# A hybrid decoder step on eight cores: own slots for two low parts, an earlier state load, and twelve attention items at another place in the queue

## The chip, the cores and the metric

The kernel runs on all 8 cores of one Trainium2 chip, two dies of four cores. Each core computes an eighth of the tokens; there is no exchange between cores. The time is the device time in microseconds (us) of the slowest core. Engines: PE is TensorE's matmul part and PEld its weight loads, DVE is VectorE, ACT is ScalarE, POOL is GpSimd, SP is SyncE, which issues most DMAs.

## The reference

One layer of a decoder trunk over 1024 prompt tokens and 8 sample tokens, each sample with its own cache and retention state.

```python
hn = rms_norm(x, norm_mix)
rq, rk, rv, rg, aq, ak, av, gr, ga = split(hn @ w_in)     # 1024 -> 7424 columns
ro, ret_s1 = retention(rq, rk, rv, ret_s0)                # 4 heads, 128 keys, 256 values
ro = group_norm(ro) * silu(rg)
# 12 attention heads of 64: three groups (window, dilation) = (128,1), (512,4), (2048,16)
ao = merge_by_denominators(attention(aq, ak, av))         # 4 heads of 64 are left
merged = sigmoid(gr) * (ro @ w_ret_branch) + sigmoid(ga) * (ao @ w_att_branch)
x = x + merged @ w_out
gate, up = split(rms_norm(x, norm_ffn) @ w_gate_up)       # 1024 -> 2 x 2816
x = x + (silu(gate) * up) @ w_down
y = rms_norm(x, norm_final)
```

The outputs are y, the retention states of prompt and samples (the sample's is the old state times a decay plus a key-value product), and the new key and value rows of each attention group.

## The kernel before

**Tokens.** A core owns the 128 prompt tokens congruent to its number modulo 8 and one sample token (held twice, so that a moving operand has 130 columns); `own` also holds 128 tokens of a partner residue, 258 columns in all. All 1024 tokens lie transposed in `xt`, as a high part and a low part whose sum is the exact value.

**Panels.** All weights pass as 144 panels of [128, 8 x 128], 512 KB each, in one fixed order. The numbers matter: 0-1 keys of group 0 (N_K0), 2-3 its values (N_V0), 4-5 its queries (N_Q0), 6-7 keys and 8-9 values of group 1 (N_K1, N_V1), 10-11 and 12-13 queries of groups 1 and 2, 14-15 keys and 16-17 values of group 2 (N_K2, N_V2), 18-21 retention queries (N_RQ), 22-25 retention keys (N_RK), 26-33 and 34-41 gates, 42-49 retention values (N_RV), 50-57 gates, 58-65 and 66-67 the branches, 68-75 the output projection, 76-119 gate and up, 120-143 down.

**Slots.** `ring_plan` (L98) gives each panel a slot of SBUF. The first eight slots are a ring; later stages add slots as other buffers die. SyncE walks the panels in order (`panel`, L472): for each it waits until the slot's previous panel has been used, then issues the DMA. One wait holds up all panels behind it.

**Units.** Most panels are an *own unit*: 8 accumulated fp32 products (16 matmul instructions) on the core's own tokens, written to one of two PSUM halves `own_ps` and evicted by VectorE (L1168, L1534). Panels 0-1 and 22-25 are *full units* over all 1024 tokens: weights and tokens are split into high and low parts, and per eighth of the contraction (a step k) nine matmuls run (L578). ScalarE makes the high part of a panel (`high`, L899); VectorE makes the low part (`low`, L1158 through L1153) from the raw panel and writes it over the raw panel, in the same slot. Panels 2-3 are `values0` (L606): 192 matmuls of 256 columns. The sample token's value for group 0 is a VectorE product of the raw panels with one column (`sample_values`, L1184 to L1198), so it stands ahead of `low(2)` and `low(3)` in VectorE's queue. Behind them come the reciprocal root of the own tokens and `sample_rstd`, for which ScalarE waits before it copies the first keys out of PSUM (`tokens_out`, L912 to L919); their PSUM is what `values0` writes to.

**Tasks.** Smaller pieces are placed behind a given step of a given panel (`PLACED`, L136; `STEP_AT`, L145). All engines walk the panels in order and run their share of a task at that place, so a task's place sets its rank in the queues of TensorE, VectorE and ScalarE alike. Tasks use two PSUM halves `task_ps` in turn. The 12 attention items (3 groups x 4 heads) have three tasks each: `scores` (TensorE, L635 to L650; then VectorE adds the distance penalty and finds the maximum, L1244 to L1249; then ScalarE the exponentials, L958), `turn` (TensorE transposes the probabilities, L658; ScalarE copies them to `prob_t`, L966) and `values` (TensorE, L675 to L681; VectorE copies the output, L1254). A step s of the items runs values(s-2), scores(s) and turn(s-1). In the kernel before, scores 0 and 1 and turn 0 stand behind panels 19 to 21, and the rest inside the retention keys 22 to 24: at step k = 0, 2, 4, 6 values and scores, at k = 1, 3, 5, 7 a turn. Within a panel n VectorE does first a due `low`, then tasks at steps below the last, then the eviction of unit n, then the tasks behind the last step; ScalarE does `high` first as well. The high parts of retention keys 22 to 25 are due at panels 19 to 22.

**Retention and state.** Each retention key head gives decay-weighted products with the queries (`decay_a`, `decay_b`, `key_rows`), then eight loads of tokens are split and mixed with them (L823), then the retention values follow. Behind panel 44 `sample_ret` (L787 to L790) multiplies the sample's query with the old state `s_state`, 512 KB, which GpSimd's queue loads once the mixing of the tokens has ended (L1133).

Of the kernel before, what the change touches and what calls it, by code (L numbers as in the profile page):

```python
# [38 lines left out]
HEADS, DK, DV = 4, 128, 256  # L39
# [38 lines left out]
N_K0, N_V0, N_Q0, N_K1, N_V1, N_Q1, N_Q2, N_K2, N_V2 = 0, 2, 4, 6, 8, 10, 12, 14, 16  # L78
# [14 lines left out]
FREED, ONCE, TOKENS, LATE = range(8, 12), range(12, 16), range(16, 20), range(20, 25)  # L93
# [4 lines left out]
def ring_plan():  # L98

    queue, slots, before, use = list(range(RING)), [], [], []  # L100
    last, count = [-1] * N_SLOTS, [0] * N_SLOTS
    for n in range(PANELS):
        for first, more in ((FIRST_FREED, FREED), (FIRST_ONCE, ONCE), (FIRST_TOKENS, TOKENS), (FIRST_LATE, LATE)):
            if n == first:
                queue = list(more) + queue
        i = queue.pop(0)
        if i not in ONCE:
            queue.append(i)
        count[i] += 1
        slots.append(i)  # L110
        before.append(last[i])
        use.append(count[i])
        last[i] = n
    return slots, before, use
# [30 lines left out]
STEP_AT = [((19, LAST), None), ((20, LAST), (21, LAST))]  # L145
STEP_AT += [((N_RK + h, 2 * x), (N_RK + h, 2 * x + 1)) for h in range(HEADS - 1) for x in range(4)]
# [9 lines left out]
TASK = {}  # L156
# [88 lines left out]
def build(nc, a, out):  # L245
    ctx = ExitStack()
    with ctx:
# [50 lines left out]
        s_state = at(R1 + 44192, "s_state", [HEADS, DV])  # L298
# [55 lines left out]
        prob_t = at(R4 + 13440, "prob_t", [384])  # L354

# [51 lines left out]
        def lo_of(n):  # L407
            return w_lo[:, SLOT[n]]
# [62 lines left out]
        def _(sy):  # L471
            def panel(n):  # L472

                if BEFORE[n] >= 0:
                    panel_done(sy, BEFORE[n])
                if n == FIRST_FREED:

                    panel_done(sy, N_RG - 1)
# [45 lines left out]
        def _(pe):  # L524
# [81 lines left out]
            def values0():  # L606
# [3 lines left out]
                h, l = SPLITS.index(N_V0) % HI, SLOT[N_V0]  # L610
# [485 lines left out]
        def _(gp):  # L1096
# [31 lines left out]

            gp.wait_ge(big_done, B_U + 1)
# [3 lines left out]
            gp.dma_start(s_state[:], a["state"]).then_inc(late_loaded["state_loaded"], 16)  # L1133
# [15 lines left out]
        def _(dve):  # L1149
# [33 lines left out]
            def sample_values():  # L1183
# [14 lines left out]
                dve.wait_ge(v0_summed, 2)  # L1198
# [16 lines left out]
            sample_values()  # L1215
# [13 lines left out]
            for k in range(1, KT):  # L1229
                dve.wait_ge(x_squared, k + 1)  # L1230
                if k > 1:
                    dve.wait_ge(x_summed, k - 1)
                dve.tensor_tensor(sq_sum[:], sq_sum[:], sq_x[:, k % 2, :], ALU.add).then_inc(x_summed, 1)

# [497 lines left out]
```

## Time and profile before

| | us |
|---|---|
| median of 3 runs | 475.46 (475.2 to 476.16) |
| the profiled execution | 476.2 |
| its span, from first to last instruction of core 5 | 474.4 |
| spans of cores 0 to 7 | 456.1, 472.4, 474.1, 459.9, 466.4, 474.4, 474.2, 460.5 |
| HBM traffic over the span | 188 GB/s, 87.27 MB read |

The profile is a page on the slowest core, and a trace that can be asked for waits, for a timeline of each engine and for busy time by stretch. A row of a timeline is: start, length, engine, line of the kernel, operation, output<-inputs, shape, count; in brackets the idle time ahead of it and who ended it. Matmuls overlap, so a row's length can reach a little into the next row. The granted clock of TensorE (PEclk) is 1.00 at 2.4 GHz and 0.50 at 1.2 GHz.

### The profile page before, as it was taken

Reading aid. Unit: us, or ns where it says so; the run is one execution under the profiler, and the core shown is the slowest. Engines: PE = TensorE matmul, PEld = TensorE weight load, DVE = VectorE, ACT = ScalarE, POOL = GpSimd, SP = SyncE. Lnnn points to the kernel's source line nnn. Section 1 sums busy time; section 2 is a strip of 40 time slices with the busy share of each in tenths; the row PEclk is TensorE's granted clock in tenths of the full one; section 3 lists DMA queues with packets and bytes.
Section 4 is the critical chain, followed back from the end, with each engine's and each line's share of the span. In section 5 each row is a group of like instructions: output and inputs, shape, how many; then the busy total and the mean of one; then the engine's idle time right before and its main releaser. Section 6 shows DMA issues by size and latency. Waiting matters only on the chain.

```text
span 474.4 us, 8248 instructions; the slowest of 8 cores (456.1 to 474.4 us)
## 1 busy us (share of the span) xinstructions
PE 442.7 (93%) x3466; PEld 423.2 (89%) x3466; DVE 166.1 (35%) x447; ACT 102.9 (22%) x213; POOL 18.2 (4%) x27
## 2 busy tenths in 40 slices
PE   5993999998999999988999699999999999999995
PEld 2983999997889999988999699889999999999994
DVE  1569611115433423655100115565332222221002
ACT  2583403004323222520231002120220100010000
POOL 0000103003000000000000202000000000000000
PEclk9897999999899999998999969999999999999999
DMA  5883107599410127399970797767988888876001
GB/s 182 316 317 98 60 1 183 170 245 259 103 46 26 46 69 203 94 288 321 334 252 1 216 296 238 236 211 203 318 281 293 289 299 281 268 261 216 1 0 46
DMA packets 25428, 89.76 MB, mean 189 GB/s; under 512 B 3100, under 2 KB 3392, under 8 KB 25264
## 3 DMA queue, kind: packets, MB, share of 16 engines
q1 hardware_dynamic: 23728, 84.45, 56.6%
q0 software_dynamic: 1376, 4.49, 3.6%
q8 instruction: 28, 0.46, 0.4%
q10 hardware_dynamic: 288, 0.30, 0.2%
q14 instruction: 8, 0.07, 0.1%
HBM read 87.27 MB, written 1.95 MB: 188 GB/s over the span
## 4 chain that ended last, share of the span: by engine, by line
PE 79%; DVE 8%; DMA 7%; ACT 2%; issue 2%; SPq 1%; DVEq 0%; ACTq 0%
PE own_ps L558 46%; PE big_ps L823 7%; PE big_ps L578 7%; DMA own<-in_x_own 4%; PE own_ps L578 3%; DMA s_state<-in_state 2%; PE big_ps L620 2%; PE big_ps L621 2%; PE big_ps L622 2%; DMA tok_raw<-in_x_tok 2%; PE task_ps L710 2%; PE task_ps L697 1%; SPq L499 1%; DVE v_part L1193 1%; DVE xt L1162 1%
## 5 line engine op out<-in xcount | busy, mean ns | idle before, releaser
L558 PE MATMUL own_ps<-own,w_raw 128*128 128x130 f32 (+1 forms) x416 | 55.9, 292 | 0.8 <-DVE gate_g L1168 0.5
L558 PEld LDWEIGHTS own_ps<-own,w_raw 128*128 128x128 f32 x416 | 52.4, 190 | 3.9 <-issue 2.1
L578 PE MATMUL big_ps<-xt,w_hi 128*128 128x342 f32 x192 | 50.5, 345 | 4.7 <-ACT xt L903 4.3
L578 PEld LDWEIGHTS big_ps<-xt,w_hi 128*128 128x128 f32 x192 | 33.0, 196 | 8.4 <-ACT xt L903 5.1
L1174 DVE TENSOR_TENSOR gate_up<-own_ps,rstd 128x130 f32<-128x130 f32 x44 | 12.9, 294 | 56.5 <-PE own_ps L558 56.4
L578 PE MATMUL own_ps<-xt,w_hi 128*128 128x342 f32 x96 | 31.4, 327 | 0.0
L558 PE MATMUL own_ps<-hn,w_raw 128*128 128x130 f32 x256 | 29.0, 274 | 0.0
L558 PEld LDWEIGHTS own_ps<-hn,w_raw 128*128 128x128 f32 x256 | 28.8, 190 | 0.0
L620 PE MATMUL big_ps<-w_hi,xt 128*128 128x256 f32 x64 | 19.1, 298 | 7.6 <-ACT k L918 7.6
L578 PE MATMUL big_ps<-xt,w_lo 128*128 128x342 f32 x96 | 23.5, 326 | 0.0
L823 PE MATMUL big_ps<-mix_hi,tok_lo 128*128 128x512 f32 (+3 forms) x64 | 21.6, 338 | 0.0
L823 PE MATMUL big_ps<-mix_lo,tok_hi 128*128 128x512 f32 (+3 forms) x64 | 21.6, 338 | 0.0
L1088 ACT ACTIVATE gate_up<-gate_up 128x130 f32<-128x130 f32 x22 | 6.9, 312 | 67.6 <-DVE gate_up L1174 67.6
L823 PE MATMUL big_ps<-mix_hi,tok_hi 128*128 128x512 f32 (+3 forms) x64 | 21.3, 333 | 0.0
L1509 DVE TENSOR_TENSOR x<-x,own_ps 128x130 f32<-128x130 f32 x16 | 4.7, 291 | 46.1 <-PE own_ps L558 46.1
L558 PE MATMUL own_ps<-own,w_freed 128*128 128x130 f32 x128 | 16.9, 289 | 3.6 <-DVE gate_r L1168 3.4
L620 PEld LDWEIGHTS big_ps<-w_hi,xt 128*128 128x128 f32 x64 | 13.0, 203 | 7.8 <-issue 7.8
L558 PEld LDWEIGHTS own_ps<-own,w_freed 128*128 128x128 f32 x128 | 16.0, 202 | 4.1 <-issue 2.5
L558 PE MATMUL own_ps<-mixed,w_raw 128*128 128x146 f32 x128 | 19.4, 317 | 0.0
L558 PEld LDWEIGHTS own_ps<-mixed,w_raw 128*128 128x128 f32 x128 | 18.9, 217 | 0.0
L558 PE MATMUL own_ps<-hn,w_tokens 128*128 128x130 f32 x160 | 18.8, 275 | 0.1
L621 PE MATMUL big_ps<-w_lo,xt 128*128 128x256 f32 x64 | 18.8, 294 | 0.0
(251 smaller groups left out, 802.2 us busy)
## 6 DMA issues: line engine op xcount, KB each, us to landing
w_raw<-in_w_all SPq DMA_DIRECT2D x62, 512.0 KB, 5.7
w_freed<-in_w_all SPq DMA_DIRECT2D x22, 512.0 KB, 6.1
w_tokens<-in_w_all SPq DMA_DIRECT2D x19, 512.0 KB, 5.3
w_late<-in_w_all SPq DMA_DIRECT2D x19, 512.0 KB, 5.0
x_raw<-in_x_all SPq DMA_DIRECT2D x8, 513.0 KB, 15.8
w_raw<-in_w_qk SPq DMA_DIRECT2D x8, 512.0 KB, 6.1
tok_raw<-in_x_tok SPq DMA_DIRECT2D x8, 512.0 KB, 8.2
w_once<-in_w_all SPq DMA_DIRECT2D x4, 512.0 KB, 13.2
```

The costliest lines, as they stand in the source:

```text
L499: sy.dma_start(x_raw[:, k, :], a["x_all"][k]).then_inc(x_loaded[k], 16)
L558: mm = pe.matmul(ps[:, 0:m.shape[1]], w[:, k, :], m, start=first and k == 0, stop=last and k == nk - 1)
L578: mm = pe.matmul(dst[:, 0:PART], w[:, k, :], x[:, k, PART * part:PART * part + PART], start=start, stop=stop)
L620: pe.matmul(dst, xt_hi[:, k, t], w_hi[:, h:h + 2, k, :], start=k == 0, stop=False)
L621: pe.matmul(dst, xt_hi[:, k, t], w_lo[:, l:l + 2, k, :], start=False, stop=False)
L622: mm = pe.matmul(dst, xt_lo[:, k, t], w_hi[:, h:h + 2, k, :], start=False, stop=k == KT - 1)
L697: mm = pe.matmul(ps[:, c:c + piece.shape[1]], lhs, piece, start=start, stop=stop)
L710: mm = pe.matmul(ps[:, c:c + Q_N[kt]], k_ret[:, P * kt:P * kt + P], q_ret[:, h, PER_TILE * kt:P], start=True, stop=True)
L823: mm = pe.matmul(dst, tok[:, kt, c], mix[:, block], start=kt == 0 and x == 0, stop=kt == TILES - 1 and x == 2)
L1088: act.activation(gate_up[:, f % 2, 1, :], gate_up[:, f % 2, 0, :], ACT.Silu).then_inc(gate_silu, 1)
L1162: dve.scalar_tensor_tensor(out=xt_lo[:, k, :], in0=x_raw[:, k, :], scalar=gains[:, 0, k:k + 1], in1=xt_hi[:, k, :].bitcast(F32), op0=ALU.m ...
L1174: dve.tensor_tensor(dst, ps[:, 0:T], factor, ALU.mult).then_inc(own_free[u % 2], 1)
```

## The change

1. Slots 4 and 5 are taken out of the first ring. The low parts of panels 2 and 3 are written there instead of over their raw panels. The two slots join the ring at panel 8, and SyncE waits there until `values0` has ended. By this, panels 4 and 5 lie in slots 6 and 7, and panels 6 and 7 in slots 0 and 1, so that they wait for panels 0 and 1 to be used; from panel 12 on each waits for the panel eight ahead or so, as before.
2. `sample_values` moves on VectorE from ahead of the low parts to behind the sums of squares.
3. The old state gets other bytes, shared with `prob_t`, and its load moves on GpSimd's queue from behind the mixing of the tokens to behind the last load of a decay table. It waits for the last of the 12 items' values.
4. The items' steps 0 to 13 stand behind the last step of panels 8 to 21; each has values, scores and turn together. None is left in the retention keys.

```diff
--- before.py
+++ after.py
@@ -90,17 +90,18 @@
 SPLITS = [N_K0, N_K0 + 1, N_V0, N_V0 + 1] + [N_RK + h for h in range(HEADS)]
 
 
-FREED, ONCE, TOKENS, LATE = range(8, 12), range(12, 16), range(16, 20), range(20, 25)
+LOW, FREED, ONCE, TOKENS, LATE = range(4, 6), range(8, 12), range(12, 16), range(16, 20), range(20, 25)
+FIRST_LOW = N_V1
 FIRST_FREED, FIRST_ONCE, FIRST_TOKENS, FIRST_LATE = N_RG + RING, N_RG + RING + 4, N_RV + 12, N_RV + 16
 N_SLOTS = LATE[-1] + 1
 
 
 def ring_plan():
 
-    queue, slots, before, use = list(range(RING)), [], [], []
+    queue, slots, before, use = [i for i in range(RING) if i not in LOW], [], [], []
     last, count = [-1] * N_SLOTS, [0] * N_SLOTS
     for n in range(PANELS):
-        for first, more in ((FIRST_FREED, FREED), (FIRST_ONCE, ONCE), (FIRST_TOKENS, TOKENS), (FIRST_LATE, LATE)):
+        for first, more in ((FIRST_LOW, LOW), (FIRST_FREED, FREED), (FIRST_ONCE, ONCE), (FIRST_TOKENS, TOKENS), (FIRST_LATE, LATE)):
             if n == first:
                 queue = list(more) + queue
         i = queue.pop(0)
@@ -142,8 +143,7 @@
           (N_GU, LAST): ["norm2"], (N_DOWN + KT * 3 - 1, LAST): ["norm_final"]}
 
 
-STEP_AT = [((19, LAST), None), ((20, LAST), (21, LAST))]
-STEP_AT += [((N_RK + h, 2 * x), (N_RK + h, 2 * x + 1)) for h in range(HEADS - 1) for x in range(4)]
+STEP_AT = [((N_V1 + s, LAST), (N_V1 + s, LAST)) for s in range(ITEMS + 2)]
 for _s, (_first, _second) in enumerate(STEP_AT):
     _list = PLACED.setdefault(_first, [])
     _list += [f"{_k}{_s - _d}" for _d, _k in ((2, "values"), (0, "scores")) if 0 <= _s - _d < ITEMS]
@@ -295,7 +295,6 @@
         rog = at(R1 + 17152, "rog", [KT, T])
         merged_f = at(R1 + 27552, "merged_f", [KT, T])
         x2 = at(R1 + 40032, "x2", [KT, T])
-        s_state = at(R1 + 44192, "s_state", [HEADS, DV])
         diag = at(R1 + 48288, "diag", [2 * HEADS, P])
         s_next = at(R1 + 52384, "s_next", [HEADS, DV])
         s_row = at(R1 + 56480, "s_row", [AH * SK])
@@ -352,6 +351,7 @@
         x_rstd = at(R4 + 9280, "x_rstd", [SEQ])
         gate_g = at(R4 + 9280, "gate_g", [KT, T])
         prob_t = at(R4 + 13440, "prob_t", [384])
+        s_state = at(R4 + 13440, "s_state", [HEADS, DV])
 
 
         own_ps = ctx.enter_context(nc.psum_tensor("own_ps", [P, 2, 512], F32))
@@ -405,7 +405,7 @@
                     return buf[:, i - first, 0:TILES_IN[n]]
 
         def lo_of(n):
-            return w_lo[:, SLOT[n]]
+            return w_lo[:, LOW[n - N_V0] if n in (N_V0, N_V0 + 1) else SLOT[n]]
 
         def hi_of(n):
             return w_hi[:, SPLITS.index(n) % HI]
@@ -473,6 +473,9 @@
 
                 if BEFORE[n] >= 0:
                     panel_done(sy, BEFORE[n])
+                if n == FIRST_LOW:
+
+                    sy.wait_ge(big_done, B_V0 + 2)
                 if n == FIRST_FREED:
 
                     panel_done(sy, N_RG - 1)
@@ -607,7 +610,7 @@
 
                 hi, lo = weights(N_V0)
                 weights(N_V0 + 1)
-                h, l = SPLITS.index(N_V0) % HI, SLOT[N_V0]
+                h, l = SPLITS.index(N_V0) % HI, LOW[0]
                 for b in range(2):
                     ps = big_slot(B_V0 + b)
                     for q in range(4):
@@ -1126,11 +1129,12 @@
                 gp.wait_ge(dec_ready, 2 * (h - 1) + 1)
                 load_decay(h)
 
+            gp.wait_ge(task_done, TASK[f"values{ITEMS - 1}"] + 1)
+            gp.dma_start(s_state[:], a["state"]).then_inc(late_loaded["state_loaded"], 16)
             gp.wait_ge(big_done, B_U + 1)
             gp.tensor_copy(mixed[:, :, :, P:T], own[:, :, P:T].unsqueeze(2).to_broadcast([P, KT, HEADS, 2])).then_inc(sample_mixed, 1)
 
             gp.wait_ge(big_done, B_U + KT)
-            gp.dma_start(s_state[:], a["state"]).then_inc(late_loaded["state_loaded"], 16)
             gp.dma_start(s_keys[:], a["s_keys"]).then_inc(late_loaded["keys_loaded"], 16)
             gp.dma_start(s_row[0:1, :], a["c_sample"]).then_inc(late_loaded["bias_loaded"], 16)
             gp.dma_start(s_vals[:], a["s_vals"]).then_inc(late_loaded["vals_loaded"], 16)
@@ -1195,7 +1199,6 @@
                             if k < KT - 1:
                                 step(ins)
                     ins.then_inc(v0_summed, 1)
-                dve.wait_ge(v0_summed, 2)
 
             dve.memset(warm[:], 0.0).then_inc(warm_set, 1)
             low_piece(0, slice(0, EARLY_K))
@@ -1212,7 +1215,6 @@
                     dve.tensor_tensor(own_sq[:], xo_sq[:, 0, :], xo_sq[:, 1, :], ALU.add).then_inc(own_summed, 1)
                     step(dve.tensor_tensor(x_sample[:], own[:, :, P], gains[:, 0, :], ALU.mult))
                     step.settle()
-            sample_values()
             low(2)
             low(3)
             task_read(dve, "own_sum")
@@ -1231,6 +1233,7 @@
                 if k > 1:
                     dve.wait_ge(x_summed, k - 1)
                 dve.tensor_tensor(sq_sum[:], sq_sum[:], sq_x[:, k % 2, :], ALU.add).then_inc(x_summed, 1)
+            sample_values()
 
             def best(i):
 
```

## Rows read from the trace of the kernel before

**Rows 1.** The page, part 1: busy us (share of the span), instructions.

```profile
PE 442.7 (93%) x3466; PEld 423.2 (89%) x3466; DVE 166.1 (35%) x447; ACT 102.9 (22%) x213; POOL 18.2 (4%) x27
```

**Rows 2.** Spans of the cores: us from first to last instruction, mean granted clock.

```profile
core 5: 474.4 us, clock 0.969
```

**Rows 3.** Waits of PE, core 5: waited for: total us, times, longest.

```profile
PE big_ps L620 <- ACT k L918: 7.6, 1, 7.6
...
PE task_ps L787 <- DMA s_state<-in_state: 4.3, 1, 4.3
...
PE task_ps L675 <- ACT prob_t L966: 1.8, 1, 1.8
```

**Rows 4.** Windows, core 5: busy by engine, then PEclk, DMA share, GB/s.

```profile
44.90:49.00 4.10, 4.10 (x19) 4.10 (x20) 3.96 (x7) 2.02 (x3) 0.00 (x0) 0.51 0.00 0
120.00:124.00 4.00, 4.00 (x22) 3.40 (x22) 2.75 (x6) 0.73 (x3) 0.00 (x0) 0.57 0.96 250
272.00:276.00 4.00, 4.00 (x19) 4.00 (x20) 0.24 (x2) 0.00 (x0) 0.00 (x0) 0.50 1.02 277
276.00:290.00 14.00, 14.00 (x97) 14.00 (x96) 2.44 (x8) 2.40 (x3) 0.00 (x0) 0.82 0.91 290
```

**Rows 5.** Timeline, DVE, 22 to 76 us: start, us, operation, [idle before].

```profile
33.31 0.28 DVE L1190 TENSOR_SCALAR v_part<-w_raw,x_sample 128x128 f32<-128x128 f32 x1
...
39.24 2.36 DVE L1153 TENSOR_TENSOR w_lo<-w_raw,w_hi 128x1024 fp32r<-128x1024 f32 x2
...
53.73 2.56 DVE L1233 TENSOR_TENSOR sq_sum<-sq_sum,sq_x 128x1024 f32<-128x1024 f32 x2 [0.51 <-DVE sq_sum L1233]
```

**Rows 6.** Timeline, ACT, 20 to 76 us.

```profile
35.69 1.99 ACT L910 ACTIVATE sq_x<-x_raw 128x1024 f32<-128x1024 f32 x2
43.51 0.26 ACT L915 ACTIVATE s_kv<-own_ps,sample_rstd 128x2 f32<-128x2 f32 x1 [5.83 <-DVE sample_rstd L1221]
```

**Rows 7.** Timeline, PE of core 2, 214 to 222 us.

```profile
216.95 2.02 PE L558 MATMUL own_ps<-own,w_freed 128*128 128x130 f32 x16 [2.58 <-DVE gate_r L1168]
```

**Rows 8.** Timeline, PE, 66 to 123 us, the own units 5 to 10.

```profile
75.67 17.68 PE L558 MATMUL own_ps<-own,w_raw 128*128 128x130 f32 x96
```

**Rows 9.** Chain that ended last, 0 to 474 us: start, us, what.

```profile
261.60 9.84 DMA s_state<-in_state
```

**Rows 10.** Timeline, POOL, 0 to 300 us.

```profile
76.79 4.66 POOL L1115 TENSOR_TENSOR k<-k,x_rstd 128x1024 f32<-128x1024 f32 x2 [20.88 <-ACT x_rstd L981]
```

**Rows 11.** Timeline, DVE, 100 to 190 us, the items.

```profile
118.73 1.23 DVE L1153 TENSOR_TENSOR w_lo<-w_raw,w_hi 128x1024 fp32r<-128x1024 f32 x1 [1.72 <-ACT w_hi L899]
...
127.30 0.62 DVE L1244 SCALAR_TENSOR_TENSOR score<-dist,consts,task_ps 128x384 f32<-128x384 f32 x1 [0.59 <-PE task_ps L645]
...
141.40 0.48 DVE L1244 SCALAR_TENSOR_TENSOR score<-dist,consts,task_ps 128x256 f32<-128x256 f32 x1 [0.35 <-PE task_ps L648]
...
160.41 0.35 DVE L1244 SCALAR_TENSOR_TENSOR score<-dist,consts,task_ps 128x128 f32<-128x128 f32 x1
```

**Rows 12.** Timeline, ACT, 72 to 190 us, the items.

```profile
118.61 0.47 ACT L966 ACTIVATE prob_t<-task_ps 128x384 f32<-128x384 f32 x1
118.98 1.05 ACT L899 ACTIVATE w_hi<-w_raw 128x1024 fp32r<-128x1024 f32 x1
...
129.34 0.47 ACT L966 ACTIVATE prob_t<-task_ps 128x384 f32<-128x384 f32 x1
...
143.24 0.39 ACT L966 ACTIVATE prob_t<-task_ps 128x256 f32<-128x256 f32 x1
...
161.61 0.19 ACT L958 ACTIVATION_READ_ACCUMULATOR prob<-score,neg_max 128x1 f32 x1
```

**Rows 13.** Timeline, PE, 66 to 123 us, the first items.

```profile
113.58 2.05 PE L558 MATMUL own_ps<-own,w_raw 128*128 128x130 f32 x16
115.47 0.49 PE L658 MATMUL task_ps<-consts,prob 128*128 128x128 f32 x3
...
119.22 0.82 PE L675 MATMUL task_ps<-v,prob_t 128*32 128x64 f32 x22 [1.84 <-ACT prob_t L966]
```

## The prediction

> **What bounds the kernel.** I first read the engine shares: TensorE works 93% of the span, every other engine under 36% [rows 1]. So the end moves only by what TensorE waits for, or by the clock at which it runs; work that moves from one place in its queue to another is worth nothing by itself. Then the spans of the cores: the time is that of the slowest, core 5 [rows 2], and the table above has three more within 2 us of it, so a gain has to reach all four. Then TensorE's own waits on core 5 [rows 3]: 7.6 us ahead of the first values, 4.3 us for the old state, 1.8 us for the first transposed probabilities. The reader should see that these three lie exactly where the diff edits. Last the granted clock [rows 4]: it is 0.51, 0.57 and 0.50 just behind those three waits and 0.82 for 14 us more behind the last. 0.5 is 1.2 GHz, 1.00 is 2.4 GHz. A wait here costs its length and then half of each microsecond at the low level.
>
> **A, the start.** Before the first values TensorE waits for ScalarE's copies of the first keys, which frees their PSUM; ScalarE waits for VectorE's sample_rstd. On VectorE the sample's value products start at 33.31 and the low parts at 39.24 [rows 5]: 5.93 us of work that nobody needs until the end of the values stand in front. The low parts had to wait for them only because they overwrite the raw weights. With their own slots they start at 33.3 instead; their high parts were ready by then (ScalarE was at its squares at 35.69 [rows 6]). rstd is then ready about 5.9 us earlier, at 37.5. ScalarE's three squares end at 35.69 + 1.99 = 37.7, so the copies that started at 43.51 start at 37.7 [rows 6]: a gain of 5.8 us, and squares, not VectorE, are late next. The wait of 7.6 shrinks to 1.8 us. Every core's values wait is of this kind, since all its links are engine work.
> The clock: 4.1 us at 0.51 behind the 7.6 us wait cost 2.0 us [rows 4]. Behind 1.8 us it may or may not fall: behind 1.8 us it fell on core 5 [rows 3, 4], behind 2.58 us on core 2 the next unit took its full-speed 2.02 us [rows 7]. I count 0 for the slowest core, bounds 0 and 2.0.
> The products themselves now follow the sums of squares. Those ended at 53.73 + 2.56 = 56.3 [rows 5]; 5.8 earlier is 50.5, and the products end 5.9 us behind, near 56.4. They are needed where the values end, 4 us ahead of the unit at 75.67 [rows 8], now near 66. Cover 9 us: cost 0. Without the cover they would cost what is left of 5.9.
> On the sync queue, key panels 6 and 7 now wait for the first keys to end, and value panels 8 and 9 for the end of the first values. In before, the six units 5 to 10 took 17.68 us from 75.67 [rows 8]; two have 1.8, the four with 258 columns (17.68 - 3.6) / 4 = 3.5 each. So panel 8 is wanted at 75.67 + 1.8 + 7.0 = 84.5, some 13 us behind the end of the values. A load of this size on the chain took 9.84 us [rows 9], in a fuller queue. All panels behind them on the sync queue wait with them, but none of those could start before that moment either. Cost 0. The first scores need GpSimd's scaling of the keys: 76.79 + 4.66 = 81.5, and their new place opens at 84.5 + 3.5 = 88 [rows 8, 10]: 0 again.
>
> **B, the items.** Twelve items of scores, turn and values leave the retention keys, where steps of 9 matmuls stood between them, and go one behind each of the own units 8 to 21. TensorE executes the same instructions, so what changes is who is late. Removed: the 1.8 us wait and the 4 us at clock 0.57 behind it (4.0 x 0.43 = 1.7 us) [rows 3, 4], 3.5 us.
> Added: in gap s TensorE runs values(s-2), scores(s), turn(s-1), then one unit, then values(s-1), which needs ScalarE's copy of turn(s-1). That copy is queued behind the exponentials of item s, and these behind VectorE's maximum of item s. The chain from the end of scores(s), by width: 384: score start 127.30 to copy end 129.34 + 0.47 = 129.81, 2.51 us; 256: 141.40 to 143.24 + 0.39, 2.23 us; 128: 160.41 to 161.61 + 0.19 plus a copy of about 0.3 (estimate, a little under the 0.39), 1.69 us [rows 11, 12]. Two handovers of 0.14 each, as from the copy's end 118.61 + 0.47 to the values at 119.22, make 2.79, 2.51 and 1.97 [rows 12, 13]. In that time TensorE has a turn, which I take as half its 0.49 since the transposes overlap what follows, and a unit with its edges, 113.58 to 115.47 = 1.89 us [rows 13]: 2.13. It idles 0.66 us in two gaps of width 384, some 0.2 in the first (turn_v1 fills it), 0.5 in four of width 256, none in those of 128: 3.5 us.
> The last gaps are worse. Behind unit 18 values 8 wait for VectorE's eviction and copy of v2, 0.6 us (estimate: two copies of small tiles, a little less than one score pass of 0.62, as TensorE's transpose covers part). Behind unit 19 VectorE has, ahead of the eviction and of the copy that frees values 9, the low part of retention key 0 (1.23 us), and that waits for ScalarE's high part (1.05 us), which is queued behind the exponentials of item 10 [rows 11, 12]. From the end of scores 10 (the parts without a row are estimates from the chain of width 128): 0.9 maximum, 0.8 exponentials and copy, 1.05, 1.23, 0.55 eviction and output, 0.2 handovers = 4.7 us, against 0.1 + 1.9 + 0.4 + 0.4 = 2.8 on TensorE until turn 10, which waits for that buffer: 1.9 us. Gap 21 adds 0.2. Sum 2.7; new stalls 6.2 us. Edges at steps of the keys that vanish give some 0.2 back.
> B therefore loses 6.2 - 3.5 - 0.2 = 2.5 us on core 5. Bounds: if the engines overlap the chain better, a gain of 3.5; if the clock falls in the 1.9 us stall as it did in the 1.8 us one, a loss of 4.2. I take 2.5, since each link has its own row.
> The Trainium skill, page TensorE: Matmul & The Clock Gate, section on the second HAM failure mode (depth-cycling), says that frequent micro-idles between groups of matmuls make the clock swing between its levels. The trace has both answers: an idle of 2.58 us on core 2 with the next unit at full speed [rows 7], and the drop behind 1.8 us on core 5 [rows 3, 4]. By that rule the time would come out as in rival (3) below, which is priced from rows.
>
> **C, the old state.** The load was issued at 261.60 and took 9.84 us; TensorE idled 4.3 us for it [rows 3, 9]. Moved, it is issued on GpSimd's queue behind the last decay table, in the last retention key, when the last values have long freed the bytes. Sixteen gate units of 1.8 us and the mixing of the tokens lie between there and its use: a cover of more than 29 us against a landing of 9.84, cost 0. GpSimd's queue does nothing there but wait. The state's 512 KB now compete with the first token loads instead of the late panels; should they delay the tokens, that is a cost of up to 2 us (half a megabyte at the 277 GB/s of rows 4 is 1.9), and I take 0, since the tokens are converted only when the last key has ended. Gain: 4.3 us, and the clock behind it, 4.0 x 0.50 + 14 x 0.18 = 4.5 us [rows 4]. Together 8.8. Late next is nothing for 20 us: units follow from panels that landed long before. The bound below is 4.3, if the sixteen one-column matmuls pull the clock down without a stall.
>
> **Sum.** Core 5: 474.4 - 5.8 + 2.5 - 8.8 = 462.3. Another of the slow cores may have no clock loss to give back at B, or a shorter state wait; I add 1.5 for the slowest: 463.8 span. The profiled execution took 476.2, 1.8 over its span, and lies 0.7 over the median of 475.46: 463.8 + 1.8 - 0.7 = 464.9. The 2.0 us of clock behind A come back on part of the cores; I take half of them for the slowest after all: **463.9**.
>
> **Rivals.** (1) The gaps are clean: ScalarE's order costs nothing, B gains 3.5 instead of losing 2.5: 463.9 - 6 = 458. For: the keys stage had slack. Against: the serial chain is longer than a unit in each row. Chance 0.13. (2) The clock behind the state stays low although the wait is gone, since one-column matmuls and the next units keep TensorE thin: 463.9 + 4.5 = 468.4. Against: full clock ran through other stages of small matmuls. Chance 0.12. (3) The clock falls repeatedly in the gaps, three or four times at 1.7 us each: 463.9 + 6 = 470. Chance 0.10. (4) The edit at the start does nothing because another link (a late weight panel) ends the wait: 463.9 + 5.8 = 469.7. Chance 0.03. (5) Slower: the item stage from gap 0 to gap 13, at full clock about 3.5 + 12 x 1.9 + 16 us of tasks = 42 us, runs at 1.2 GHz throughout, because each unit is followed by a short idle. Every microsecond at the low level loses half, so 12 us of gain are gone after 24 us at that level; the whole stage doubled less the 6 us of stalls that it would absorb is +36, near 500. Chance 0.04.
>
> **How the numbers follow.** Forecast 0.58, 463.9 with own bounds 461 to 466.5. Range 459.5 to 469: takes in (2), much of the forecast's and part of (1) and (3), and leaves out about 0.18. What measurement can tell from no change is 0.2%, 1 us. Faster 0.94, same 0.02 (a (3) that is longer), slower 0.04.
>
> **What would show it.** A right: the wait for ScalarE's first key copy near 1.8 us, the values starting at about 39 on core 5's clock of events. B right: new TensorE waits for prob_t of 0.5 to 0.7 us in six or seven gaps, one of nearly 2 us near unit 19 released by VectorE's output copy; no idle in the retention keys. C right: no wait for s_state, clock 1.00 behind it. Wrong would be: prob_t waits absent, clock near 0.5 in the gaps, a wait for panels 8 or 9, or the state's load delaying the tokens.

## The result, and the profile of the changed kernel

| | before | changed |
|---|---|---|
| median, us | 475.33 (474.65 to 476.16, 4 executions) | 483.99 (478.5 to 484.42, 4) |
| ratio to before | | 1.0181, 95% interval [1.0153, 1.021] |
| profiled execution, us | 476.2 | 483.87 |
| its longest span, us | 474.4 | 482.0 |

Slower by 8.7 us where 11.4 us of gain were forecast. All four executions of the changed kernel are slower than all four of the old one. What happened is in the spans of the cores. The view of the cores of the changed kernel:

```profile
core 0: 482.0 us, clock 0.924
core 1: 482.0 us, clock 0.919
core 2: 454.8 us, clock 0.994
core 3: 464.0 us, clock 0.979
core 4: 461.3 us, clock 0.981
core 5: 453.5 us, clock 0.992
core 6: 474.9 us, clock 0.927
core 7: 478.1 us, clock 0.926
```

Four cores run 453.5 to 464.0 us, as forecast or better. The cores 0 and 1, and 6 and 7, have a mean granted clock of 0.92 to 0.93 and lie 11 to 28 us behind. Where the clock is low is seen in windows of core 0, with one of core 1, and of core 6, with one of core 7 (PEclk is the third number from the right):

```profile
255.00:266.00 11.00, 11.00 (x93) 11.00 (x92) 2.67 (x12) 0.00 (x0) 2.40 (x4) 1.00 0.82 228
266.00:268.00 2.00, 2.00 (x17) 2.00 (x16) 0.57 (x2) 0.00 (x0) 0.00 (x0) 0.87 1.02 292
...
280.00:424.00 144.00, 143.75 (x1078) 141.88 (x1077) 45.50 (x133) 17.21 (x37) 0.56 (x1) 0.81 0.80 234
...
428.00:440.00 12.00, 12.00 (x110) 12.00 (x109) 2.33 (x8) 2.39 (x5) 0.00 (x0) 1.00 0.80 253
```

```profile
266.00:268.00 2.00, 2.00 (x17) 2.00 (x16) 0.79 (x2) 0.58 (x1) 0.00 (x0) 0.85 0.98 328
```

```profile
120.00:128.00 8.00, 6.42 (x54) 6.04 (x53) 4.85 (x10) 5.08 (x11) 2.58 (x5) 1.00 0.78 216
128.00:130.00 2.00, 2.00 (x14) 2.00 (x13) 1.84 (x4) 0.00 (x0) 0.00 (x0) 0.83 1.11 143
130.00:285.00 155.00, 153.47 (x966) 149.81 (x965) 40.51 (x136) 29.74 (x79) 4.89 (x9) 0.81 0.53 172
...
290.00:300.00 10.00, 9.81 (x87) 9.65 (x87) 5.90 (x17) 2.39 (x3) 2.72 (x2) 1.00 0.81 240
```

```profile
128.00:130.00 2.00, 2.00 (x14) 2.00 (x14) 1.97 (x4) 0.23 (x1) 0.00 (x0) 0.85 0.95 222
```

This is a third level, 0.81, that the profiled execution of before does not have (the 0.82 of [rows 4] is a mean: 0.50 up to about 281 us, then 1.00). It begins from full clock. On core 0 TensorE had been busy for all 11.00 us ahead; on core 6 it had idled 1.58 of the 8 us ahead, and was busy from 124 us on. It stays some 160 us (266 to 426, 128 to 287), and the clock returns to 1.00 with TensorE still busy. Both cores of a pair (0 and 1, 2 and 3, and so on) enter and leave it together, to about a quarter of a microsecond: 0.87 and 0.85, 0.83 and 0.85 in the windows where it begins. As an estimate, 160 us at 0.81 lose 160 x 0.19 = 30 us of full-speed work at most; where waits and stretches at 0.50 lie inside it is less. Each of the four executions had one or two pairs in this state. Here and below a pair is counted, and called at 0.81, when the mean clock of its two cores over the whole execution is 0.93 or less; an execution without such a pair is called undisturbed.

The rest of the profile is the forecast one. TensorE's waits on the undisturbed core 5 of the changed kernel, which answer to [rows 3] (lines lie 3 or 4 further down):

```profile
PE big_ps L623 <- ACT k L921: 1.7, 1, 1.7
PE task_ps L661 <- DVE o_all L1257: 1.6, 1, 1.6
...
PE task_ps L678 <- ACT prob_t L969: 0.9, 2, 0.5
...
PE task_ps L684 <- DVE v L1464: 0.6, 1, 0.6
```

The wait for the old state is gone. Timelines of the same core, DVE, ACT and PE, against [rows 5, 6, 13]:

```profile
32.95 2.36 DVE L1157 TENSOR_TENSOR w_lo<-w_raw,w_hi 128x1024 fp32r<-128x1024 f32 x2
...
49.50 0.28 DVE L1194 TENSOR_SCALAR v_part<-w_raw,x_sample 128x128 f32<-128x128 f32 x1
```

```profile
37.36 0.45 ACT L919 ACTIVATE k<-own_ps 128x340 f32<-128x340 f32 x1
```

```profile
38.58 0.36 PE L623 MATMUL big_ps<-w_hi,xt 128*128 128x256 f32 x1 [1.66 <-ACT k L921]
...
117.88 0.43 PE L684 MATMUL task_ps<-v,prob_t 128*128 128x64 f32 x2 [0.63 <-DVE v L1464]
...
123.04 0.33 PE L661 MATMUL task_ps<-consts,prob 128*128 128x128 f32 x1 [1.58 <-DVE o_all L1257]
```

The low parts start 6.3 us earlier, the first values at 38.58 as forecast (about 39), and the stall near unit 19 is released by VectorE's output copy, 1.58 us against the 1.9 us forecast.

### The profile page after: what moved, and what is told of

Same layout as the page of the kernel before. It is cut to its first block, busy times and chain, and to the rows that moved or that the text cites. A ratio compares the mean times of both kernels' runs of the same rounds, so it can differ in the third digit from the quotient of the medians.

```text
span 482.0 us, 8246 instructions; the slowest of 8 cores (453.5 to 482.0 us)
## 1 busy us (share of the span) xinstructions
PE 461.4 (96%) x3466; PEld 443.5 (92%) x3466; DVE 166.0 (34%) x447; ACT 102.6 (21%) x213; POOL 18.2 (4%) x27
## 4 chain that ended last, share of the span: by engine, by line
PE 84%; DVE 5%; DMA 5%; ACT 2%; issue 1%; SPq 1%; DVEq 0%; ACTq 0%
PE own_ps L561 52%; PE big_ps L826 7%; PE big_ps L581 6%; DMA own<-in_x_own 3%; PE own_ps L581 3%; PE big_ps L623 2%; PE big_ps L624 2%; PE big_ps L625 2%; DMA tok_raw<-in_x_tok 2%; PE task_ps L713 1%; PE task_ps L700 1%; SPq L502 1%; PE own_ps L865 1%; PE task_ps L729 1%; PE task_ps L801 1%
## 5 line engine op out<-in xcount | busy, mean ns | idle before, releaser
L581 PE MATMUL big_ps<-xt,w_hi 128*128 128x342 f32 x192 | 47.8, 331 | 4.1 <-ACT xt L906 4.1
L561 PE MATMUL own_ps<-hn,w_raw 128*128 128x130 f32 x256 | 34.5, 308 | 0.0
L561 PEld LDWEIGHTS own_ps<-hn,w_raw 128*128 128x128 f32 x256 | 34.3, 223 | 0.0
L561 PE MATMUL own_ps<-hn,w_late 128*128 128x130 f32 x160 | 21.7, 308 | 0.0
L561 PEld LDWEIGHTS own_ps<-hn,w_late 128*128 128x128 f32 x160 | 21.5, 223 | 0.0
L561 PE MATMUL own_ps<-own,w_freed 128*128 128x130 f32 x128 | 18.6, 311 | 2.9 <-DVE gate_r L1172 2.9
L561 PE MATMUL own_ps<-hn,w_tokens 128*128 128x130 f32 x160 | 21.0, 298 | 0.0
L561 PEld LDWEIGHTS own_ps<-own,w_freed 128*128 128x128 f32 x128 | 17.9, 224 | 3.2 <-issue 3.1
L561 PEld LDWEIGHTS own_ps<-hn,w_tokens 128*128 128x128 f32 x160 | 20.7, 213 | 0.0
L581 PEld LDWEIGHTS own_ps<-xt,w_hi 128*128 128x128 f32 x96 | 18.6, 194 | 0.0
```

The source lines that it names most:

```text
L561: mm = pe.matmul(ps[:, 0:m.shape[1]], w[:, k, :], m, start=first and k == 0, stop=last and k == nk - 1)
L581: mm = pe.matmul(dst[:, 0:PART], w[:, k, :], x[:, k, PART * part:PART * part + PART], start=start, stop=stop)
```

## The experiments

All of them run on 8 cores, in five groups; the kernels of one group shared one chip with the kernel before. The groups ran on four chips (two on chip 2), and the chips differ greatly in how often the level of 0.81 comes. So two numbers are given for each kernel: the time of the undisturbed executions, and in how many a pair of cores is at 0.81. A ratio given below is of undisturbed executions.

**Group 1, chip 2: the parts alone.** The kernel before took 475.82 us there (median of 13). A, the start, is points 1 and 2 of the change (these are parts of its edit; the diff above has the rest):

```diff
-    queue, slots, before, use = list(range(RING)), [], [], []
+    queue, slots, before, use = [i for i in range(RING) if i not in LOW], [], [], []
...
-            return w_lo[:, SLOT[n]]
+            return w_lo[:, LOW[n - N_V0] if n in (N_V0, N_V0 + 1) else SLOT[n]]
...
-            sample_values()
             low(2)
```

> Only part A (own slots for the two low parts, sample products later). Theory 1, the clock level of 0.81 comes with dense retention keys (part B): this kernel keeps the items in them, so no core goes to 0.81, and it gains the 6 us by which the wait for the first key copies shrank (7.6 to 1.7): 469. Theory 2, it comes when the long waits that rested TensorE are gone, whichever they are: A removes the first of three, so 0.81 may show on some pairs, then the slowest core is at 480 or above. Theory 3, it comes when cores of a pair start the values closer together (38 to 39.5 us in the changed kernel against 40.2 to 46.9 before), which part A causes: 0.81 here as often as in the whole change, 480.

Measured: 469.15 us (467.26 to 470.56), ratio 0.9857 [0.9819, 0.9895], that is 6.7 us of gain; no pair at 0.81 in 4 executions.

B, the items between the own units:

```diff
-STEP_AT = [((19, LAST), None), ((20, LAST), (21, LAST))]
-STEP_AT += [((N_RK + h, 2 * x), (N_RK + h, 2 * x + 1)) for h in range(HEADS - 1) for x in range(4)]
+STEP_AT = [((N_V1 + s, LAST), (N_V1 + s, LAST)) for s in range(ITEMS + 2)]
```

> Only part B (the 12 items behind own units 8 to 21). Theory 1 (dense retention keys without items between their steps): two cores at a time go to 0.81 near the first retention key, for some 160 us, which costs up to 0.19 x 160 = 30 us: slowest core near 500, all of the loss of the change and more. Theory 2 (lost rests): the 7.6 us wait at the start and the wait for the state remain, only the middle one is replaced by 3 us of short ones: no 0.81, within 1 us of before: 475. Theory 3 (aligned starts): no 0.81, 475.

Measured: 489.0 us (median of 12). In 7 of the 12 a pair is at 0.81, at 488.74 to 491.39; the five others take 477.18 to 478.9, ratio 1.0036 [0.9997, 1.0074].

C, the old state's load:

```diff
-            gp.dma_start(s_state[:], a["state"]).then_inc(late_loaded["state_loaded"], 16)
...
+            gp.wait_ge(task_done, TASK[f"values{ITEMS - 1}"] + 1)
+            gp.dma_start(s_state[:], a["state"]).then_inc(late_loaded["state_loaded"], 16)
```

> Only part C (old state loaded early). The trace gives 4.3 us of wait and 4.5 us of low clock behind it back on the slow cores: 467. Theory 1: no 0.81. Theory 2: the rest before the retention values is gone, so 0.81 can come there as on cores 0 and 1 of the changed kernel (from 266 us): then 480 or above. Theory 3: no 0.81.

Measured: 467.07 and 467.71 us undisturbed, ratio 0.9823 [0.9779, 0.9866]; 488.13 and 489.07 with a pair at 0.81.

A and C without B:

> Parts A and C without B: the items stay in the retention keys. Theory 1: no 0.81 and the sum of both gains, 475.5 - 6 - 8 = 461, faster than both kernels. Theory 2: two of three rests are gone, 0.81 on some pairs in the retention values, 480. Theory 3: 0.81 as often as in the whole change, 480.

Measured: 462.41, 463.82 and 466.05 us, and 482.58 with a pair at 0.81. What follows: each part changes the undisturbed time by about what the sum said. With B the level comes in 7 of 12 executions, where the kernel before has it in 0 of 13; with C in 2 of 4, which are few.

**Group 2, chip 1.** Three kernels to tell why B brings it, and A with B. B with a rest put back ahead of the retention keys:

```diff
                 elif N_RK <= n < N_RG:
+                    if n == N_RK:
+                        pe.wait_ge(w_split, len(SPLITS))
                     full_unit(n, B_RK + n - N_RK)
```

> Part B alone, plus one rest: ahead of the first retention key TensorE waits until the low parts of all four retention keys are made, some 2.3 us (from the order of the queues: the last high part 1.05 us and low part 1.23 us are still ahead). Theory 1, the 0.81 level comes from the density of the keys without items: the keys stay as dense as in part B alone, which went to 0.81 in 7 of 12 executions, so about half of these do too, with 488 us. Theory 2, it comes because the pause just ahead of the keys is gone: the pause is back, so none or nearly none at 0.81, and 2 us more than the 478 of the undisturbed executions of part B: 480.

The items kept in the keys, but at other steps of them:

```diff
-STEP_AT += [((N_RK + h, 2 * x), (N_RK + h, 2 * x + 1)) for h in range(HEADS - 1) for x in range(4)]
+STEP_AT += [((N_RK + h, 2 * x + 1), (N_RK + h + x // 3, (2 * x + 2) % KT)) for h in range(HEADS - 1) for x in range(4)]
```

> The kernel before with the items of the retention keys one step later, so that the first values no longer wait for their transposed probabilities: the 1.8 us pause and the low clock behind it go, and the keys keep their items. Theory 1 (density): no 0.81, 475.5 - 3 = 472.5. Theory 2 (lost pause): 0.81 on a pair in some executions, as in part B alone, with a slowest core near 485.

A and B together:

> Parts A and B without C: the whole change with the wait for the old state back. Both theories: 0.81 near the retention keys as in part B alone (7 of 12), none in the retention values. Undisturbed 475.5 - 6.5 + 2.5 = 471.5, disturbed 485.

The whole change with that rest and one more wait, for the load of `s_keys`, ahead of the fourth retention value. That wait turned out to cost no idle time, so only the rest ahead of the keys is put to the test:

> The whole change plus two pauses: the wait for all low parts ahead of the retention keys (2.3 us), and behind the third retention value unit a wait for the sample's keys, which are loaded where the old state was loaded before (some 4 us, then low clock). Theory 1 (density): 0.81 in at least half of the executions, 480 or more. Theory 2 (lost pauses): no 0.81; the undisturbed time of the change, 455 to 464 by its fast cores, plus 2.3 and about 8 us: 472.

Measured: here the kernel before itself took 515.56 us (494.22 to 518.56), with a pair at 0.81 in all of its 11 executions. B with the rest 515.9 us, the shifted items 515.58, A and B 489.78, the whole change with the rests 487.56 (466.88 in the one undisturbed execution). The first two questions can't be judged on such a chip. What it does show: the level is no invention of the change. Stretches can be counted by the mean clock of a pair: in the traces a pair at 0.92 has one stretch of 160 us and a pair at 0.86 two; 0.81 would be three, which no trace shows. So counted, before and the two kernels without A have 113 stretches in 92 pair-executions (one pair in one execution), the two with A 17 in 36. Core 0 of B with the rest shows where half of those begin that were profiled without A (6 of 12 on the eight pairs of B with the rest and of the shifted items):

```profile
44.00:49.00 5.00, 5.00 (x23) 5.00 (x24) 4.76 (x8) 2.65 (x4) 0.00 (x0) 0.50 0.00 0
49.00:53.00 4.00, 4.00 (x34) 4.00 (x34) 3.26 (x4) 3.20 (x4) 0.00 (x0) 0.94 0.02 4
53.00:56.00 3.00, 3.00 (x25) 3.00 (x25) 2.29 (x2) 0.41 (x1) 1.27 (x2) 0.81 0.26 64
56.00:212.00 156.00, 152.20 (x1029) 142.55 (x1028) 41.70 (x147) 30.14 (x90) 10.13 (x12) 0.81 0.36 109
...
216.00:240.00 24.00, 18.88 (x163) 18.05 (x162) 16.03 (x42) 9.58 (x23) 0.00 (x0) 1.00 0.71 218
```

The clock rises from 0.50 to 1.00 in the first values and falls to 0.81 a few microseconds later. With A, which takes most of the low stretch at the start away, no pair of the two profiled kernels began there; theirs begin at 76, 220 and 280 us.

**Group 3, chip 2 again: the frequency.** The whole change once more, the same with the rests, A with C, and B:

> The whole change (A, B and C) once more, beside the kernel before on one chip. Theory T0 (the level of 0.81 is a property of a chip and its moment, and the change as such has no part in it): pairs of cores at 0.81 as often as in the kernel before on this chip, and undisturbed cores at 454 to 456 us. Theory T4 (the removed waits in the keys and the state provoke the level, above all B): more pairs at 0.81 than in the kernel before; on a calm chip nearly every execution near 484 against 475.

> The whole change with two short rests of TensorE put back: it waits for all splits to be made ahead of the first retention key's own unit place, and for the keys' load ahead of the fourth retention value. T2 (the level starts because the rests are gone): clearly fewer pairs at 0.81 than in the whole change on the same chip, time near 465 in the undisturbed executions. T0 or T1 (density of the keys): as many as in the whole change.

> A and C without B. T4 and T1: few pairs at 0.81 (1 of 16 pair-executions on the earlier chip) while the whole change has many (one or two pairs in each of four executions); undisturbed time 462 to 464, so clearly faster than before. T0: as many pairs at 0.81 as in the whole change on this chip.

> B alone. T1: as many pairs at 0.81 as in the whole change, 489 where one is hit, 477 to 479 else. T0: no more than the kernel before on this chip.

Measured, beside 475.85 us for the kernel before (0 of 17 with a pair at 0.81):

| kernel | with a pair at 0.81 | undisturbed, us | ratio of these |
|---|---|---|---|
| whole change | 5 of 7, at 479.29 to 485.36 | 462.2, 463.89 | 0.9724 [0.9698, 0.975] |
| with the rests | 6 of 8 | 467.62, 469.13 | 0.9836 [0.981, 0.9862] |
| A and C | 3 of 7, at 481.26 to 485.53 | 460.86 to 462.47 | 0.9692 [0.9673, 0.9712] |
| B | 6 of 13 | 476.47 to 479.25 | 1.0038 [1.0023, 1.0054] |

Undisturbed, the whole change takes the time that was forecast, but its median over all seven is 479.38 us. No good of the rest ahead of the keys is seen: 6 of 8 as against 5 of 7, at some 5 us of cost. Core 6 of that kernel shows why it could not stop one already begun:

```profile
128.00:130.00 2.00, 1.07 (x8) 0.81 (x7) 1.93 (x6) 1.08 (x2) 0.00 (x0) 0.87 0.78 160
...
132.00:134.00 2.00, 2.00 (x8) 2.00 (x8) 0.00 (x0) 0.00 (x0) 0.00 (x0) 0.50 0.66 238
...
136.00:284.00 148.00, 145.50 (x920) 141.64 (x919) 38.68 (x130) 28.66 (x77) 4.89 (x9) 0.81 0.49 155
```

The level begins within the first of these windows, just ahead of the rest. The clock falls behind the rest to 0.50 and comes back to 0.81, not to 1.00, until 288. The traces also mend the price of B. Its forecast stall of 1.9 us near unit 19 takes 1.58, and on some cores the clock falls behind it, on others not (in the same execution core 0 stays at 1.00). Core 2 of B alone, timeline and window:

```profile
131.54 0.33 PE L657 MATMUL task_ps<-consts,prob 128*128 128x128 f32 x1 [1.58 <-DVE o_all L1253]
```

```profile
132.00:136.00 4.00, 4.00 (x24) 4.00 (x24) 1.93 (x5) 1.96 (x6) 0.00 (x0) 0.57 0.75 216
```

**Group 4, chip 13: is it the lost pause?** C takes a pause of 4 us and the 0.50 stretch behind it away. The first kernel keeps the early load and puts the pause back, by a wait for a later load, that of the sample's values (`s_vals`):

```diff
                     pe.wait_ge(late_loaded["state_loaded"], 16)
+                    pe.wait_ge(late_loaded["vals_loaded"], 16)
```

> C alone (early load of the old state), but TensorE's wait is put back: ahead of the sample's products it also waits for the load of the sample's values, which lands about as late as the state did before (estimate 3 to 4 us of idle, then the 0.50 stretch behind it as in rows 4). T8 (what keeps the kernel before free of the 0.81 level is the pause with its stretch at the low clock; C took one away): none or nearly none of the executions has a pair at 0.81, time 472 to 476. T9 (the pause is not what protects): pairs at 0.81 as often as in C alone beside it, the undisturbed time the same 472 to 476.

> C alone, beside C with the pause. T8 and T9: undisturbed 467 to 468, with a pair at 0.81 in about half of the executions (2 of 4 on the earlier occasion) and then 485 to 490. If none is hit here, the level on this chip has nothing to do with C.

> B alone with a TensorE rest of about 2 us ahead of the first retention key, which B had taken from there. T8: fewer pairs at 0.81 than the 13 of 25 executions of B alone, near none. T9: about half of the executions. Undisturbed time 479 to 482 in both (B alone 477 to 479, plus the rest and the clock behind it).

> A alone. It also takes a pause away (7.6 us to about 2) and the 0.51 stretch behind it, at 40 to 49 us. T8 in its widest form (each removed pause provokes the level): pairs at 0.81 in a third to half of the executions. T8 only for the pauses at 120 and 272: none, as in the four executions so far, and 467 to 470, so 0.985 of before.

Measured, beside 476.03 us for the kernel before (1 of 17 with pairs at 0.81): C with the pause 476.47 us, 0 of 12; C alone 468.86, 2 of 6 (467.4 to 469.11 undisturbed, ratio 0.9848 [0.9826, 0.9869]); B with the rest 481.38, 1 of 5, ratio 1.0115 [1.0094, 1.0136]; A alone 470.61, 0 of 5, ratio 0.9873 [0.9849, 0.9897]. The pause did what it was made for. Core 1 of C with the pause, its wait and its windows, then the same windows of C alone:

```profile
PE task_ps L788 <- DMA s_vals<-in_s_vals: 4.0, 1, 4.0
```

```profile
266.00:272.00 6.00, 2.68 (x22) 2.46 (x20) 0.62 (x2) 0.00 (x0) 0.00 (x0) 0.98 0.99 294
272.00:276.00 4.00, 3.32 (x16) 3.35 (x16) 0.00 (x0) 0.00 (x0) 0.00 (x0) 0.50 1.02 380
276.00:290.00 14.00, 14.00 (x92) 14.00 (x92) 2.67 (x10) 2.40 (x3) 0.00 (x0) 0.78 0.63 226
```

```profile
266.00:272.00 6.00, 6.00 (x51) 6.00 (x51) 1.81 (x6) 1.04 (x2) 0.00 (x0) 1.00 0.98 296
272.00:276.00 4.00, 4.00 (x35) 4.00 (x34) 0.62 (x2) 1.35 (x2) 0.00 (x0) 1.00 1.02 322
276.00:290.00 14.00, 13.70 (x120) 13.34 (x118) 9.38 (x22) 2.40 (x3) 2.72 (x2) 1.00 0.93 291
```

With group 1, C alone has the level in 4 of 10 executions and C with the pause in 0 of 12; if both had the same frequency, a split this one-sided would come 3 times in 100. On chip 13 alone (2 of 6 against 0 of 12) it would come 1 time in 10. So the lost pause is the likely cause for C, but not shown. B with the rest (1 of 5) tells nothing against 13 of 25. A alone takes the longest pause away and has the level in 0 of 9. At the rate of a third that was expected if each removed pause provokes the level, none in nine would come 3 times in 100, so in that form the idea is unlikely.

**Group 5, chip 14: the pauses in the whole change.** The late pause put back (the line above), and both:

> The whole change, with TensorE's pause of some 4 us and its 0.50 stretch put back behind panel 44 (it also waits for the sample's values' load). Undisturbed 470 to 473 (463 plus 8.8). T8 (each of the removed pauses at 120 and 272 us protects for a while): fewer pairs at 0.81 than the whole change (11 executions, 9 hit), but still some, about half of the executions as in B alone, since the pause ahead of the retention keys is still gone. T9 (a property of the moment): about four in five executions.

> The same, and a rest of about 2 us ahead of the first retention key too. Undisturbed 474 to 477. T8: none or one of the executions has a pair at 0.81. If as many as in the kernel with the late pause alone, the rest ahead of the keys does not protect, and what B adds is something else (the keys without small matmuls between their steps).

Measured: again a chip on which the kernel before is hit in 11 of 11 executions, 497.29 us (491.1 to 517.52). With the late pause 488.07 us, 5 of 6 hit, 472.46 in the one that is not; with both 490.99, 7 of 8, 473.8. By the mean clocks, 23 stretches in 44 pair-executions before, 11 in 24, and 15 in 32: the same half each. The undisturbed times are as expected (470 to 473, nearly 474 to 477). The question about frequency stays open: the level comes on this chip anyway, and the whole change without a pause was not run on it. Of the 9 us between the medians of before and of the first kernel some 3.5 are work and waits saved (472.46 against the 475.8 to 476.0 us of before on chips 2 and 13); the rest is not explained.

## Why the prediction was wrong

- **What bounds the kernel** held: TensorE, its three waits and its clock. But of the clock I wrote "0.5 is 1.2 GHz, 1.00 is 2.4 GHz", and every term and rival was priced with these two. **This is the step that failed**: the sum and its rivals let the clock fall only behind idle time, and a term for a clock that falls with TensorE busy was missing. There is a third granted level, 0.81, over some 160 us on a pair of cores, and it came in all four executions of the changed kernel. It makes an execution of this kernel 15 to 23 us longer (479.29 to 485.36 against 462.2 to 463.89 in group 3), and the median is one stretch over the forecast: 483.99 - 463.9 = 20.1. That the profile of before has none did not mean that a changed kernel has none.
- **A, -5.8**: measured -6.7 and -5.4 (469.15 against 475.82, 470.61 against 476.03). The wait went from 7.6 to 1.7 us on core 5, as told. I counted 0 of up to 2.0 for the clock and then took half back. A alone on chip 13 shows both answers, waits and 40:44 windows of cores 0 and 1:

```profile
PE big_ps L624 <- ACT k L922: 1.9, 1, 1.9
...
40.00:44.00 4.00, 4.00 (x36) 4.00 (x35) 3.69 (x4) 2.43 (x3) 0.00 (x0) 1.00 0.02 4
```

```profile
PE big_ps L624 <- ACT k L922: 3.9, 1, 3.9
...
40.00:44.00 4.00, 4.00 (x22) 4.00 (x21) 3.69 (x4) 2.51 (x3) 0.00 (x0) 0.53 0.00 0
```

  "Every core's values wait is of this kind" was too simple: three of the eight still wait 3.2 to 3.9 us there, and the clock falls behind all three. It falls on two of the five others as well (2.1 us of wait on core 7, with 0.63 in the same window), so the length of the wait alone does not decide it.
- **B, +2.5**: measured +1.8 (1.0038, interval 1.1 to 2.6 us), with other contents. The gaps cost 3.1 us and not 6.2: prob_t stalls twice for 0.9 us in sum instead of seven times, v 0.6 as told, o_all 1.6 for 1.9. In its place comes the clock behind the 1.58 us stall, 4.0 x 0.43 = 1.7 us, which I had only as a bound. 3.1 + 1.7 - 3.5 - 0.2 = 1.1, at the lower end of the interval. That 2.5 lay so near 1.8 is luck: half of the forecast idle time did not come, and a loss of clock that was left out filled the gap. Rival (1), clean gaps, was half true and its gain was taken back by the clock.
- **C, -8.8**: measured -8.4 (0.9823) and -7.2 (0.9848). No wait, and 1.00 in all windows behind it. Rival (2) is out for C itself: where the level of 0.81 does not come, the clock stays at 1.00 there.
- **The sum**, 463.9, is the time of undisturbed executions (462.2 and 463.89), with a longest span of 462.0 where 463.8 was told. The profile of the second one, spans and clocks of its slowest cores, and a wait of core 1:

```profile
core 1: 462.0 us, clock 0.982
...
core 4: 461.6 us, clock 0.978
```

```profile
PE own_ps L561 <- DVE gate_r L1172: 5.0, 1, 5.0
```

  The agreement is in part luck. The sum was made for core 5, 462.3 us; that core takes 453.5 us in the first profile of the changed kernel and 457.3 in this one. The slowest cores here are slow by a wait of 5.0 us (core 1; up to 4.4 on core 4) for a gate unit's eviction near 210 us, with the clock at 0.50 behind it. That wait, 3.4 us in all on core 5 of before, has no term in the sum; the 1.5 us added for "another slow core" stood in its place.

- **The slower rival**, (5), named a wrong mechanism: the item stage at 1.2 GHz. On core 5 of the changed kernel the clock is 1.00 through it. Rivals (3) and (4) did not come either. A chance of 0.94 for faster was far too sure: it treated the clock as a matter of idle time alone, so that less idle time had to be safe.
- **A rule of the Trainium skill.** The rule that I weighed was the depth-cycling one. The page of the Trainium skill that holds it, TensorE: Matmul & The Clock Gate, has in Part 1, section Seeing it yourself, another that bears on the 0.81: a peak-current limiter takes a whole die to 13/16 of the clock (0.8125) once a third core of it runs dense matmuls, and holds it there while the load lasts. The number of the level agrees with the 0.81 of the rows; that it is this limiter is not shown. The conditions don't agree: with all eight cores dense nearly all the time the kernel before has it in 1 of 47 executions on two chips; it takes pairs, not a die (cores 2 and 3 stay at 0.99 and 0.98 while 0 and 1 are at 0.92), and it ends after 160 us under the same load. By this rule of the Trainium skill nearly the whole kernel before would run at 0.81, and on chips 2 and 13 it did not. A rival "the denser kernel reaches the level" belonged in the list; its price, 15 to 23 us, stands only in the later runs.

What stays open is what in B provokes the level, and whether a pause protects at all and, if so, by its idle time or by the 0.50 behind it. That B does provoke it is shown on chip 2, without the mechanism: 13 of 25 executions against 0 of 30 of the kernel before. Whether it is the retention keys without small work between their steps wasn't settled: A with C, whose keys keep the items, has it in 4 of 11, the whole change in 9 of 11 (4 of these in its first measurement, where before stayed at 474.65 to 476.16 us), which would come by chance 8 times in 100. On chip 2 alone it is 4 of 11 against 5 of 7, which would come 1 time in 3. Nor is it known why two chips show the level in every execution of the kernel before.

**The best version** depends on what is asked. A with C has the lowest median on a calm chip, 462.47 us against 475.85 in group 3, but 4 of its 11 executions on chip 2 take 481 to 486; the mean of the 11 is 470.1. A alone has 467.26 to 470.91 in all 9, mean 469.5. The whole change has a mean of 476.9 on chip 2, no gain over before. On chips 1 and 14 every version with A that was run there was faster than before by 6 to 28 us in the median.

## What to carry to other kernels

Where TensorE is over 90% busy on all cores, look at the granted clock not only for 0.50 but for a long stretch at 0.81, core by core, in every execution's mean clocks and not in one profile; an edit that removes idle time needs a rival for it, priced at 0.19 of its length at most (30 us here, of which 15 to 23 came). Measure such an edit over many executions and on more than one chip, beside the old kernel, and judge the engines' terms on undisturbed cores and the frequency by counts. Between a version with less idle time and one that is steady, the steady one may be the better.

## What the hardware showed that I had not expected

- A granted clock of 0.81 for some 160 us on both cores of a pair at once, beginning from 1.00 with TensorE busy, once or twice on a pair in one trace; pairs can begin together (three near 20 us in the kernel with both pauses on chip 14) or apart (128 and 266 us); behind a rest inside it the clock goes to 0.50 and back to 0.81.
- The same kernel (before) is hit in 0 of 30 executions on chip 2, 1 of 17 on chip 13, and 11 of 11 on each of the chips 1 and 14; its median goes from 475.8 to 497.3 and 515.6 us by that.
- On chip 1, without A, 6 of the 12 profiled stretches begin a few microseconds behind the rise from 0.50 to 1.00 in the first values; the one profiled on the calm chips begins at 128 us.
- A stall of 1.58 us was followed by 0.50 on some cores and by full clock on others, in one execution of one kernel.
